# Inverting the delta rule's triangles: 8 by 8 blocks by substitution on VectorE, the last level in quarters

## The chip, the cores and the metric

The kernel runs as one program on one core of a Trainium2 chip. The number that counts is the device time of one execution in microseconds (us). Engines are named as in the profile: PE is TensorE, PEld its weight loads, DVE is VectorE, ACT is ScalarE, POOL is GpSimd, SP is SyncE, which issues the large loads. All arithmetic is float32; one float32 matrix product shows as two MATMUL rows in the trace.

## What is computed

Two layers of a backbone over 256 context and 256 latent tokens. In each layer the columns of one input projection feed three groups of heads (SSD, HGRN2 and gated DeltaNet), each scanned once forward and once backward, and after them comes a mixture of 64 experts. The change is in the gated DeltaNet scan. Its core, cut from the reference:

```python
def _gdn_scan(q, k, v, g, beta, s0):
    gam = jnp.cumsum(to_chunks(g), axis=-1)
    decay = _masked_exp(gam[..., :, None] - gam[..., None, :], incl)
    kb = kc * bc[..., None]
    a_strict = jnp.where(strict, jnp.einsum('bchtk,bchsk->bchts', kb, kc) * decay, 0.0)
    lhs = a_strict + jnp.eye(CHUNK, dtype=a_strict.dtype)
    rhs = jnp.concatenate([vc * bc[..., None], kb * jnp.exp(gam)[..., None]], axis=-1)
    sol = lax.linalg.triangular_solve(lhs, rhs, left_side=True, lower=True, unit_diagonal=True)
```

So each chunk and head needs the inverse of a unit triangular matrix, identity plus A. The kernel works in chunks of 128 tokens, with four DeltaNet heads, so a step inverts four matrices of 128 by 128.

## The kernel before, in words

The scans of a layer run as eight units (`UNITS`): four chunks, each in two directions, in turn. Layer 0 needs the output of all eight; layer 1 needs the outputs of the two latent chunks alone, so that its first four units only carry states on. A unit whose output is needed is called live here (`wanted` in the code, `c in live`). The work of a unit is written out by hand in one loop per engine, each in program order, and semaphores with counts tie the engines together (`wait(name, n, l)`, `then_inc`). There is no scheduler: the order of the code is the order on each engine. In each unit DVE also finishes parts of the unit before it (`hgrn_out`, `hgrn_state`, `scores`, `gdn_end`, `ssd_out`, `ssd_state`) and prepares the next one (`hgrn_scans`, `keys`, `queries`, `hgrn_levels`). `h_levels` copies the products of HGRN's seven levels and its diagonal, in four steps, into place.

The inverse is built by doubling, in seven levels (`LEVELS`). W holds the inverse of the diagonal blocks of the present size, and its transpose. For level j, POOL masks A (in `AT`) to the blocks that join two neighbours (`masked(u, j)`, into one of two buffers `NTm`). PE multiplies it with the inverse so far (semaphore `p_ps`), ACT copies the product to SBUF (`Pm`, `p_sb`), PE multiplies with the inverse again, for both orientations (`q_ps`), and DVE subtracts the result from W (`w_next`, `t_ready`). All of it goes in two halves of two heads. Level 0 needs no second product: `w_first` subtracts from the identity. The last level makes one orientation only. Between the products of the levels PE's loop holds the other products of the unit: `decays` (cumulative sums that are exponentiated to decay matrices), `key_products`, `h_products`, `ssd_outputs`, `ends` and `h_out`. The inverse is used by `values(u)`, at the start of the next unit.

## Time and profile before

| | us |
|---|---|
| median of 3 runs | 2751.1 |
| the three runs | 2750.91, 2751.1, 2753.89 |
| span of the profiled execution | 2753.8 |
| DVE busy in it | 1261.2 |
| PE busy in it | 2452.9 |
| ACT, POOL busy in it | 653.6, 609.6 |

The span of the profiled execution is longer than two of the three runs and 0.1 us shorter than the third, 2753.89, so it stands for that one. The scans of layer 0 run from about 321 to 658 us, those of layer 1 from about 1762 to 2044 us; the rest is input projections, the output projection and the experts, which stream weights from memory. A row of the timeline gives the start of a run of instructions, its length, the engine, the line, what it writes and reads, how many instructions it joins, and in brackets how long the engine sat idle before it and what ended that. A matmul's end is modelled, so a busy PE is not a PE at its peak. "R" and "ring" are two regions of SBUF that hold the scans' tiles; units alternate between them for W and A.

### The profile page before, as it was taken

The numbers are of one execution on the slowest core, as the hardware profiler recorded it, in microseconds if no ns is written. First come the engines' busy times: TensorE is split into PE (matmuls) and PEld (weight loads), VectorE is DVE, ScalarE is ACT, GpSimd is POOL, SyncE is SP. The second block draws the span as 40 slices with busy tenths as digits, with TensorE's granted clock in tenths as the row PEclk, the third lists the DMA queues.
The fourth block names the chain that finished last, engine by engine and source line by source line (L and its number), as shares of the span: only waits on it lengthen the run. The fifth ranks groups of instructions, "written<-read, shape, count | busy, mean of one in ns | idle before, by whom it ended". The sixth has DMA issues, their size and how long they took to land.

```text
span 2753.8 us, 45775 instructions
## 1 busy us (share of the span) xinstructions
PE 2452.9 (89%) x15116; PEld 1641.3 (60%) x15117; DVE 1261.2 (46%) x2828; ACT 653.6 (24%) x1191; POOL 609.6 (22%) x640
## 2 busy tenths in 40 slices
PE   5999888888989999999996898888888999999996
PEld 2437788887745555555554345788876555555553
DVE  4442487877433333333333453467863333333333
ACT  2116342432201111111111214523221111111111
POOL 0000244532002222222221000235320122222221
PEclk9999899999989999999998899999999999999997
DMA  7642200002539999999996352200026899999994
GB/s 264 244 168 80 32 1 1 1 1 67 229 111 349 358 357 350 337 343 340 363 339 194 133 184 61 50 1 1 1 67 263 305 370 369 387 353 367 372 367 158
DMA packets 187953, 574.27 MB, mean 209 GB/s; under 512 B 55774, under 2 KB 99110, under 8 KB 148902
## 3 DMA queue, kind: packets, MB, share of 16 engines
q1 hardware_dynamic: 162982, 520.48, 50.8%
q0 software_dynamic: 24832, 51.97, 8.0%
q8 instruction: 82, 1.34, 0.2%
q14 instruction: 57, 0.47, 0.1%
HBM read 554.89 MB, written 53.15 MB: 221 GB/s over the span
## 4 chain that ended last, share of the span: by engine, by line
PE 62%; DMA 13%; DVE 12%; issue 5%; ACT 4%; POOLq 2%; DVEq 2%; ACTq 1%; POOL 0%; SPq 0%
PE ps L1815 56%; DMA featT<-ffn_rows,idx_in 8%; PE ps L1819 5%; DVE R L1157 3%; DMA R<-ffn_rows,idx_in 3%; ACT R L864 2%; POOLq L776 1%; DMA R<-in_exp_up 1%; DVE R L1436 1%; DVE ring L1157 1%; DVE featT L1157 1%; DVE R L1160 1%; DVEq L1154 1%; ACT L864 1%; DVE h L1157 1%
## 5 line engine op out<-in xcount | busy, mean ns | idle before, releaser
L1815 PE MATMUL ps<-R 128*64 128x256 f32 (+6 forms) x9232 | 1433.8, 379 | 62.9 <-DVEq L1441 16.0
L1815 PEld LDWEIGHTS ps<-R 128*64 128x64 f32 (+2 forms) x9232 | 887.2, 162 | 476.2 <-issue 251.7
L864 ACT ACTIVATE R<-ps 128x256 f32<-128x256 f32 (+3 forms) x395 | 175.4, 444 | 1073.0 <-PE ps L1815 1027.4
L1157 DVE TENSOR_TENSOR R<-R,ps 128x256 f32<-128x256 f32 (+2 forms) x256 | 151.0, 590 | 445.9 <-ACT R L864 367.1
L1815 PE MATMUL ps<-featT,ring 128*128 128x512 f32 (+1 forms) x768 | 312.8, 564 | 0.3 <-issue 0.3
L1815 PEld LDWEIGHTS ps<-featT,ring 128*128 128x128 f32 x768 | 147.0, 195 | 161.4 <-issue 156.5
L1160 DVE TENSOR_SCALAR R<-ps,idx_out 128x512 f32<-128x512 f32 x128 | 96.1, 751 | 271.4 <-PE ps L1815 271.4
L1815 PE MATMUL ps<-ring,R 128*128 128x128 f32 (+2 forms) x1008 | 205.9, 331 | 15.4 <-DVE ring L1157 9.5
L1166 DVE COPY R<-ps 128x512 f32<-128x512 f32 (+2 forms) x280 | 153.8, 549 | 131.4 <-PE ps L1819 101.7
L701 POOL TENSOR_TENSOR R<-ring,lev 128x512 f32<-128x512 f32 x56 | 72.2, 1290 | 614.1 <-DVEq L1398 308.4
L800 POOL DMA_INDIRECT ffn_sum_even<-R,idx_out x64 | 94.5, 1476 | 482.1 <-DVE idx_in L1157 354.9
L800 POOL DMA_INDIRECT ffn_sum_odd<-R,idx_out x64 | 98.3, 1537 | 437.6 <-issue 293.6
L1815 PEld LDWEIGHTS ps<-ring,R 128*128 128x128 f32 x1008 | 161.0, 204 | 41.2 <-issue 28.5
L864 ACT ACTIVATE R<-ps,idx_out 128x512 f32<-128x512 f32 x128 | 88.1, 688 | 383.2 <-PE ps L1815 383.2
L1819 PE MATMUL ps<-ident,featT 128*128 128x128 f32 x864 | 119.2, 282 | 47.2 <-DMA featT<-ffn_rows,idx_in 36.1
L1819 PEld LDWEIGHTS ps<-ident,featT 128*128 128x128 f32 x864 | 94.8, 143 | 88.4 <-DMA featT<-ffn_rows,idx_in 52.8
L769 POOL DMA_INDIRECT featT<-ffn_rows,idx_in x96 | 95.1, 991 | 197.2 <-issue 197.2
L1095 ACT ACTIVATE R<-ps 128x512 f32<-128x512 f32 x128 | 76.4, 597 | 191.9 <-PE ps L1819 191.9
L1819 PE MATMUL ps<-ident,R 128*128 128x128 f32 x616 | 104.0, 286 | 13.5 <-DMA R<-ffn_rows,idx_in 11.2
L1815 PE MATMUL ps<-ring,featT 128*128 128x256 f32 x512 | 114.9, 385 | 1.0 <-issue 1.0
L1815 PEld LDWEIGHTS ps<-ring,featT 128*128 128x128 f32 x512 | 98.6, 194 | 17.4 <-issue 4.0
L701 POOL TENSOR_TENSOR R<-R,lev 128x512 f32<-128x512 f32 x56 | 72.8, 1300 | 115.5 <-PE ps L1815 93.5
(200 smaller groups left out, 1989.3 us busy)
## 6 DMA issues: line engine op xcount, KB each, us to landing
R<-in_exp_gate SPq DMA_DIRECT2D x128, 1024.0 KB, 9.4
R<-in_exp_up SPq DMA_DIRECT2D x128, 1024.0 KB, 19.2
R<-in_exp_down SPq DMA_DIRECT2D x128, 1024.0 KB, 19.3
R<-in_w_mod SPq DMA_DIRECT2D x48, 1024.0 KB, 6.9
ring<-in_w_in SPq DMA_DIRECT2D x30, 1024.0 KB, 5.3
ring<-in_w_out SPq DMA_DIRECT2D x4, 1024.0 KB, 6.8
R<-in_w_out SPq DMA_DIRECT2D x4, 1024.0 KB, 6.4
ffn_sum_odd<-zero SPq DMA_DIRECT2D x6, 512.0 KB, 11.1
```

What stands on the lines that cost most here:

```text
L701: do(G.tensor_tensor(NTm[:, run % 2, :, :], AT[u % 2][:, :, :], lev[:, UNITS[u][1], j, :].unsqueeze(1).to_broadcast([P, HH, P]), ALU.mult) ...
L769: pool.indirect_dma_start(xg[s][0:n, :], None, f_dram, bass.IndirectOffsetOnAxis(idxG[s][0:n, 0:1].bitcast(U32), 0), bounds_check=TOK - 1, ...
L776: wide = pool.value_load(more[0:1, at_], min_val=0, max_val=1)
L800: pool.indirect_dma_start((acc_dram, acc_odd)[s % 2], bass.IndirectOffsetOnAxis(idxS[s][0:n, 0:1].bitcast(U32), 0), oe[s % 2][0:n, :], Non ...
L864: do(C.activation(out_, in_, func, **kw), name)
L1095: do(C.activation(xgT[b][:, 0:4, :].rearrange("p k t -> p (k t)"), ps[:, 0, :], ACT.Identity), "xt_sb")
L1154: dve.drain()
L1157: do(V.tensor_tensor(out_, a, b, op), name)
L1160: do(V.tensor_scalar(out_, a, s1, s2, op0, *(() if op1 is None else (op1,))), name)
L1166: do(V.tensor_copy(out_, in_), name)
L1815: return MM(out_, lhsT, rhs, start=start, stop=stop)
L1819: return nc.tensor.transpose(out_, in_, ident[0:k, 0:k])
```

## The change

Levels 0 to 2 are gone. Instead the inverses of the 8 by 8 diagonal blocks are found by substitution: ACT copies from A the four 32 by 32 diagonal squares (`own_quarters`), POOL masks and folds them so that each row keeps the 8 entries of its own block (`own_blocks`) and spreads these, PE repeats them over the rows of a block with one product (`repeats`), and DVE runs 7 steps of a multiplication and a subtraction on 128 by 4 by (7 to 1) elements, then spreads the result into W's second orientation (`own_inverse`). PE transposes it for the first one (`turn`), and ACT copies that to SBUF. Levels 3, 4 and 5 are as before (`MID` is 3). The last level works on a quarter, 64 by 64, of each matrix: two small products, and ACT copies the result into W with the sign turned. POOL masks three levels instead of seven. Around it steps have moved: on DVE `gdn_end` stands behind the first big subtraction of its unit, `keys` ahead of the third, and `h_levels` and `hgrn_levels` in a row at the unit's end without subtractions between them; on ACT both exponent steps of the next unit (`states`) stand at the end of the unit; on PE `values`, `h_state` and `ssd_scores` come first. Setup makes three small masks (`blk`, `blkq`, `unit8`), with seven more DVE instructions. Semaphores have new counts; `sp_x` and `sp_done` are one.

```diff
+    def own_blocks(u):
+        wait("dq_sb", u + 1, l)
+        do(G.tensor_tensor(dq[:, :, :], dq[:, :, :], blkq[:, :].unsqueeze(1).to_broadcast([P, HH, 32]), ALU.mult))
+        do(G.tensor_tensor(d16[:, :, :], dq[:, :, 0:16], dq[:, :, 16:32], ALU.add))
+        do(G.tensor_tensor(dc[:, :, :], d16[:, :, 0:BLK], d16[:, :, BLK:16], ALU.add))
+        if u:
+            wait("pre_ps", 3 * u, l)
+        do(G.tensor_tensor(dx[:, :, :], dc[:, :, :].rearrange("p q t -> p (q t)").unsqueeze(2).to_broadcast([P, HH * BLK, BLK]),
+                           unit8[:, :].unsqueeze(1).to_broadcast([P, HH * BLK, BLK]), ALU.mult), "nt_ready")
...
+    def own_quarters(u):
+        wait("at_ready", 2 * u + 1, l)
+        if u:
+            wait("nt_ready", (u - 1) * (MID + 1) + 1, l)
+        for b in range(4):
+            own = slice(32 * b, 32 * b + 32)
+            ins = C.activation(dq[own, :, :], AT[u % 2][own, :, own], ACT.Identity)
+        do(ins, "dq_sb")
...
-    def w_first(u):
+    def own_inverse(u):
+        d = UNITS[u][1]
+        cp(dv[:, :, :], unit8[:, :].unsqueeze(1).to_broadcast([P, HH, BLK]))
+        wait("pre_ps", 3 * u + 3, l)
+        rep = ps[:, 1, 2 * P:4 * P].rearrange("p (q t r) -> p q t r", q=HH, t=BLK)
+        for n in range(BLK - 1):
+            r, to = (n, slice(n + 1, BLK)) if d == 0 else (BLK - 1 - n, slice(0, BLK - 1 - n))
+            tt(dt8[:, :, to], rep[:, :, to, r], dv[:, :, r:r + 1].to_broadcast([P, HH, BLK - 1 - n]), ALU.mult)
+            tt(dv[:, :, to], dv[:, :, to], dt8[:, :, to], ALU.subtract)
+        if u >= 2:
+            wait("vn_ps", u - 1, l)
+        tt(W[u % 2][:, 1, :, :]..., dv[:, :, :]..., blk[:, :]..., ALU.mult, "t_ready")
...
-        w_first(u)
         if u:
             hgrn_out(u - 1)
+        own_inverse(u)
+        if u:
             hgrn_state(u - 1)
             scores(u - 1)
-        w_next(u, 1)
-        if u:
-            gdn_end(u - 1)
         gdn_rhs(u)
...
-        w_next(u, 2)
+        w_next(u, 0)
         if u:
+            gdn_end(u - 1)
             ssd_out(u - 1)
+        w_next(u, 1)
         if wanted:
             h_levels(u, 0)
-        w_next(u, 3)
         if u:
             ssd_state(u - 1)
         if more_:
             hgrn_scans(u + 1)
+            keys(u + 1)
+        w_next(u, 2)
...
+        wait("t_ready", (u + 1) * NQ, l)
+        for q in range(HH):
+            ins = mm(ps[hi, 1, q * HD:(q + 1) * HD], AT[u % 2][lo, q, hi], Wu[lo, 0, q, lo])
+        ins.then_inc(S["p_ps"], 1)
...
+        wait("p_sb", (u + 1) * (NP + 1) - 1, l)
+        for q in range(HH):
+            ins = mm(ps[lo, 3, q * HD:(q + 1) * HD], Pm[hi, q, 0:HD], Wu[hi, 1, q, hi])
+        ins.then_inc(S["q_ps"], 1)
```

DVE at the start of unit 1 of layer 0 before the change: `w_first` (`ident` is the identity, `ps` PSUM), `hgrn_out` (the copy to `featT`), `hgrn_state`, `scores`, and the first big subtraction as the 128x512 pair.

```order
L1157 TENSOR_TENSOR R<-ident,ps 128x256 [waits p_ps]
L1157 TENSOR_TENSOR R<-ident,R 128x256
L1166 COPY featT<-ps 128x256 [waits ho_ps]
L1458 SCALAR_TENSOR_TENSOR R<-R,hdec,ps 64x64 [waits hs_ps]
L1458 SCALAR_TENSOR_TENSOR R<-R,hdec,ps 64x64 x3
L1157 TENSOR_TENSOR ps<-ps,tri 128x256 [waits e_ssd,cb_ps]
L1157 TENSOR_TENSOR R<-R,ps 128x1024
L1157 TENSOR_TENSOR R<-R,ps 128x512 [waits q_ps] x2
L1157 TENSOR_TENSOR featT<-featT,ps 128x256 [waits go_ps]
```

DVE at the same place after it: the end of the substitution, its spread over 128x512, and what follows.

```order
L1208 TENSOR_TENSOR R<-ps,R 128x4x2
L1208 TENSOR_TENSOR R<-R 128x4x2
L1208 TENSOR_TENSOR R<-ps,R 128x4
L1208 TENSOR_TENSOR R<-R 128x4
L1208 TENSOR_TENSOR R<-R,blk 128x512
L1520 SCALAR_TENSOR_TENSOR R<-R,hdec,ps 64x64 [waits hs_ps]
L1520 SCALAR_TENSOR_TENSOR R<-R,hdec,ps 64x64 x3
L1208 TENSOR_TENSOR ps<-ps,tri 128x256 [waits e_ssd,cb_ps]
L1208 TENSOR_TENSOR R<-R,ps 128x1024
L1573 SCALAR_TENSOR_TENSOR R<-ps,R 128x64 [waits gks_ps]
```

The subtractions from the identity are gone, `hgrn_out` stands ahead of the substitution, and the first big subtraction with its wait for `q_ps` no longer stands between `scores` and `gdn_rhs`.

PE in unit 1 of layer 0 before, from the end of level 2 to level 3; `tri` is the product of `decays` for the next unit, which waits for DVE's `ssd_out` (`ssd_sb`), and the 128x64 products are HGRN's first step, `h_products(u, 0)`.

```order
L1815 MATMUL ps<-R 128x128 [waits p_sb]
L1815 MATMUL ps<-R 128x128 x3
L1815 MATMUL ps<-R 128x64 [waits gdn_done,r_ready,hl_ready]
L1815 MATMUL ps<-R 128x64 x7
L1815 MATMUL ps<-R 128x128 [waits t_ready,nt_ready]
L1815 MATMUL ps<-R 128x128
L1815 MATMUL ps<-R 128x128 [waits t_ready]
L1815 MATMUL ps<-R 128x128
L1815 MATMUL ps<-tri,ring 128x128 [waits m_ready,ssd_sb,at_ready]
L1815 MATMUL ps<-tri,ring 128x128 x3
```

PE in the same unit after, at the second of the three levels.

```order
L1873 MATMUL ps<-R 128x128 [waits t_ready,nt_ready]
L1873 MATMUL ps<-R 128x128
L1873 MATMUL ps<-R 128x128 [waits t_ready]
L1873 MATMUL ps<-R 128x128
L1873 MATMUL ps<-tri,ring 128x128 [waits m_ready,ssd_sb,at_ready]
L1873 MATMUL ps<-tri,ring 128x128 x3
L1873 MATMUL ps<-R 128x128 [waits p_sb]
L1873 MATMUL ps<-R 128x128 x3
L1873 MATMUL ps<-R 128x128 [waits p_sb]
L1873 MATMUL ps<-R 128x128 x3
L1873 MATMUL ps<-R 128x64 [waits gdn_done,r_ready,hl_ready]
```

The HGRN step now stands behind the level's second products, which stand behind `decays`; before, it stood ahead of both.

ACT at the end of a unit and the start of the next before: the last six copies of products, `kendT`, the exponent of SSD's decays, then `levels_abs` and `levels_exp` (128x1792) with `vn_copy` between.

```order
L864 ACTIVATE X<-ps 128x512 [waits pre_ps]
L864 ACTIVATE R<-ps 128x256 [waits p_ps] x6
L864 ACTIVATE R<-ps 128x256 [waits ke_ps]
L864 ACTIVATE R<-ps 128x1024 [waits ssd_pre]
L864 ACTIVATE R<-R 128x1792 [waits b_ready]
L864 ACTIVATE R<-ps 128x256 [waits vn_ps]
L864 ACTIVATE R<-R 128x1792
L864 ACTIVATE R<-R 128x256
```

ACT at the same place after.

```order
L886 ACTIVATE R<-ps 64x4x64 [waits p_ps]
L1050 ACTIVATE R<-ring 32x128 [waits nt_ready,at_ready]
L1050 ACTIVATE R<-ring 32x128 x3
L886 ACTIVATE R<-ps 64x4x64 [waits q_ps]
L886 ACTIVATE R<-ps 128x256 [waits ke_ps]
L886 ACTIVATE R<-ps 128x1024 [waits ssd_pre]
L886 ACTIVATE R<-R 128x1792 [waits b_ready]
L886 ACTIVATE R<-R 128x1792
L886 ACTIVATE R<-R 128x256
L886 ACTIVATE R<-ps 128x256 [waits vn_ps]
```

`own_quarters` of the next unit (32x128) stands behind the copy of the last level's first quarter product, and `levels_exp` has come ahead of `vn_copy`.

## Rows read from the trace of the kernel before

**Rows 1.** The page: busy tenths of DVE and DMA in 40 slices.

```profile
DVE  4442487877433333333333453467863333333333
DMA  7642200002539999999996352200026899999994
```

**Rows 2.** Busy time by unit: stretch, length, each engine's busy us (instructions), PEclk, DMA, GB/s.

```profile
396.94:438.73 41.79, 36.15 (x324) 33.77 (x323) 34.47 (x77) 15.07 (x33) 20.16 (x26) 1.00 0.01 2
...
568.99:613.81 44.82, 40.76 (x323) 37.93 (x322) 35.23 (x78) 14.84 (x32) 18.89 (x26) 0.89 0.01 2
613.81:648.82 35.01, 31.28 (x281) 29.14 (x280) 22.36 (x42) 11.71 (x26) 15.94 (x23) 1.00 0.06 18
...
1813.39:1840.53 27.14, 23.70 (x189) 21.71 (x188) 17.46 (x45) 8.09 (x21) 10.69 (x9) 1.00 0.01 2
...
1954.18:1999.37 45.19, 40.61 (x322) 37.87 (x321) 34.94 (x78) 14.69 (x32) 18.80 (x25) 0.89 0.01 2
```

**Rows 3.** Timeline, DVE, a live middle unit: `w_first`, first subtraction, `gdn_end`.

```profile
396.94 0.42 DVE L1157 TENSOR_TENSOR ring<-ident,ps 128x256 f32<-128x256 f32 x1
397.44 0.42 DVE L1157 TENSOR_TENSOR ring<-ident,R 128x256 f32<-128x256 f32 x1
...
404.34 0.69 DVE L1157 TENSOR_TENSOR ring<-ring,ps 128x512 f32<-128x512 f32 x1 [1.78 <-PE ps L1815]
405.23 0.69 DVE L1157 TENSOR_TENSOR ring<-ring,ps 128x512 f32<-128x512 f32 x1 [0.21 <-PE ps L1815]
406.57 0.42 DVE L1157 TENSOR_TENSOR featT<-featT,ps 128x256 f32<-128x256 f32 x1 [0.65 <-PE ps L1815]
```

**Rows 4.** Timeline, DVE, small drained instructions elsewhere in the kernel.

```profile
10.32 0.29 DVE L1157 TENSOR_TENSOR lev<-lev,tri 128x128 f32<-128x128 f32 x1
10.68 0.29 DVE L1157 TENSOR_TENSOR lev<-lev,past_ 128x128 f32<-128x128 f32 x1
...
223.97 0.17 DVE L1160 TENSOR_SCALAR amul<-mod 128x16 f32<-128x16 f32 x1
224.22 0.18 DVE L1157 TENSOR_TENSOR amul<-amul,prm 128x16 f32<-128x16 f32 x1
```

**Rows 5.** Timeline, PE: HGRN products, decays of SSD, two transposes, a level's first products.

```profile
389.48 1.16 PE L1815 MATMUL ps<-R 64*128 64x64 f32 x16 [1.34 <-DVEq L1441]
390.58 2.05 PE L1815 MATMUL ps<-tri,ring 128*128 128x128 f32 x16
...
393.36 0.38 PE L1819 MATMUL ps<-ident,R 128*128 128x128 f32 x2
...
398.79 1.06 PE L1815 MATMUL ps<-ring,R 128*128 128x128 f32 x8
```

**Rows 6.** Timeline, ACT (four 128x128, two copies of halves) and POOL (seven HGRN products).

```profile
359.42 1.28 ACT L1014 ACTIVATE ring<-past_,R 128x128 f32<-128x128 f32 x4
360.80 0.85 ACT L864 ACTIVATE R<-ps 128x256 f32<-128x256 f32 x2
...
400.87 3.06 POOL L709 TENSOR_TENSOR R<-R 128x128 f32<-128x128 f32 x7 [4.17 <-ACT R L864]
```

**Rows 7.** Timeline, DVE, a unit of layer 1 without output: subtractions of levels 3 and 6.

```profile
1828.52 0.69 DVE L1157 TENSOR_TENSOR ring<-ring,ps 128x512 f32<-128x512 f32 x1 [2.59 <-PE ps L1815]
...
1839.50 0.94 DVE L1157 TENSOR_TENSOR ring<-ring,ps 128x256 f32<-128x256 f32 x2 [0.94 <-PE ps L1815]
```

**Rows 8.** PE by single us around 445: stretch, length, busy (instructions), granted clock, DMA, GB/s.

```profile
444.00:445.00 1.00, 0.04 (x1) 1.00 0.00 0
...
446.00:447.00 1.00, 1.00 (x7) 0.50 0.00 0
```

**Rows 9.** Timeline, DVE, the end of layer 0's last unit: last subtraction, `hgrn_out`.

```profile
647.07 0.94 DVE L1157 TENSOR_TENSOR R<-R,ps 128x256 f32<-128x256 f32 x2 [2.24 <-PE ps L1815]
648.82 0.42 DVE L1157 TENSOR_TENSOR featT<-featT,ps 128x256 f32<-128x256 f32 x1 [0.81 <-PE ps L1815]
```

**Rows 10.** Timeline, PE, its first instruction.

```profile
22.43 0.37 PE L1819 MATMUL ps<-ident,X 16*128 16x16 f32 x2 [22.43 <-DVEq L1182]
```

More of the change, by code:

```diff
@@ L49 @@
 BW = 256
-RSIZE = 33700
+RSIZE = 33520
 FROW = DM + NE
@@ L248, in build @@
         Pm = cut(HH, P)
+        dq = cut(HH, 32)
+        d16 = cut(HH, 2 * BLK)
+        dc = cut(HH, BLK)
+        dx = cut(HH * BLK, BLK)
+        dv = cut(HH, BLK)
+        dt8 = cut(HH, BLK)
         e7 = cut(LEVELS, 2 * P)
@@ L2075, in _ @@
                     Wu = W[u % 2]
-                    for j in range(LEVELS):
-                        run = u * LEVELS + j
-                        wait("nt_ready", run + 1, l)
+                    lo, hi = (slice(0, HD), slice(HD, P)) if d == 0 else (slice(HD, P), slice(0, HD))
+                    if u:
+                        values(u - 1)
+                        h_state(u - 1)
+                        ssd_scores(u - 1)
+                    wait("t_ready", u * NQ + 1, l)
+                    for hf in range(2):
+                        for q in range(2):
+                            ins = turn(ps[:, 1 + hf, tk(q)], Wu[:, 1, 2 * hf + q, :])
+                        ins.then_inc(S["p_ps"], 1)
@@ new lines, in _ @@
+                    if u:
+                        wait("hgrn_done", u, l)
+                    if u >= 2:
+                        wait("gdn_done", u - 1, l)
+                    if wanted:
+                        for a in range(2):
+                            mm(ps[:, 4, tk(2 + a)], cv[:, 8 + a, tk(c)], Sg[:, d, a, :])
+                    for a in range(2):
+                        ins = mm(ps[:, 4, tk(a)], cv[:, 10 + a, tk(c)], Sg[:, d, a, :])
+                    ins.then_inc(S["gks_ps"], 1)
@@ L2079, in _ @@
+                    for a in range(MID):
+                        run = u * MID + a
+                        wait("nt_ready", u * (MID + 1) + a + 2, l)
                         for hf in range(2):
-                            if j:
-                                wait("t_ready", 2 * (run - 1) + hf + 1, l)
+                            if a:
+                                wait("t_ready", u * NQ + 2 * a + hf, l)
+                            else:
+                                wait("p_sb", u * (NP + 1) + hf + 1, l)
@@ L2105, in _ @@
[L2105 to L2107 removed]
+                        if a == 0 and u:
+                            ends(u - 1)
+                        if a == 1 and more_:
                             wait("at_ready", 2 * u + 2, l)
@@ L2113, in _ @@
                             decays(u + 1, Mg, HH, 6).then_inc(S["pre_ps"], 1)
-                        if j == 6 and not last_step:
-                            if wanted:
-                                wait("h_cp", un * 4, l)
-                            elif u:
-                                wait("gdn_done", u, l)
-                            wait("kend_ready", u + 1, l)
-                            for a in range(2):
-                                ins = turn(ps[:, 5, tk(a)], kend[:, tk(a)])
-                            ins.then_inc(S["ke_ps"], 1)
@@ new lines, in _ @@
+                        for hf in range(2):
+                            wait("p_sb", u * (NP + 1) + 2 * a + hf + 3, l)
+                            for q in range(2):
+                                got, tq = Pm[:, 2 * hf + q, :], Wu[:, 1, 2 * hf + q, :]
+                                mm(ps[:, (3, 0)[hf], tk(q)], tq, got)
+                                ins = mm(ps[:, (3, 0)[hf], tk(2 + q)], got, tq)
+                            ins.then_inc(S["q_ps"], 1)
+                        if a == 0 and u:
+                            ssd_outputs(u - 1)
@@ L2157, in _ @@
[L2157 to L2164 removed]
+                        if a == 2 and wanted:
+                            wait("h_cp", (un - 1) * 4 + 1, l)
+                            h_products(u, 1)
@@ new lines, in _ @@
+                    ins.then_inc(S["q_ps"], 1)
+                    if wanted:
+                        wait("h_cp", (un - 1) * 4 + 3, l)
+                        h_products(u, 3)
+                        wait("m_ready", 3 + 2 * u, l)
+                        wait("at_ready", 2 * u + 4, l) if more_ else wait("ssd_sb", 2 * u, l)
+                        decays(u, Ms, HS, 6).then_inc(S["ssd_pre"], 1)
+                    if not last_step:
+                        if wanted:
+                            wait("h_cp", un * 4, l)
+                        elif u:
+                            wait("gdn_done", u, l)
+                        wait("kend_ready", u + 1, l)
+                        for a in range(2):
+                            ins = turn(ps[:, 5, tk(a)], kend[:, tk(a)])
+                        ins.then_inc(S["ke_ps"], 1)
@@ L2165, in _ @@
+                    if more_:
+                        repeats(u + 1)
+                    h_out(u)
                 values(U - 1)
```

210 lines of the change are left out of this document (94 added, 116 removed).

## The prediction

> **What bounds the kernel now.** I read the 40 slices first. In the two stretches of the scans (slices 6 to 9 and 27 to 30, counted from 1) DMA is idle, DVE is at 6 to 8 tenths, and nothing is loaded ahead [rows 1]; a microsecond won there should move the expert loads behind it by one. Next I cut the scans into units, from one `w_first` to the next [rows 2]. Three kinds matter. Nine live middle units (1 to 6 of layer 0, 4 to 6 of layer 1) take 41.8 us where PE's clock is full, and 43 to 46 where it falls for a while. The last unit of each layer takes 35.0. The units of layer 1 without output take about 27.
>
> In a live middle unit DVE is the bound: 34.5 us busy in 77 merged instructions, with gaps of 0.08 us behind each instruction that drains. Real waits for another engine are only the two of the first big subtraction and the one of `gdn_end`, 1.78 + 0.21 + 0.65 = 2.6 us [rows 3]. PE's 36 us are modelled ends and hold waiting; ACT and POOL are under half [rows 2]. So in these units I count DVE instructions and then look for waits that the new order lays open. In the units without output DVE is busy 17.5 of 27.1 us and waits at nearly every level, 2.59 us at level 3, 0.94 at level 6 [rows 7]: there the chain over PE, ACT and DVE decides. The last unit is between the two: 22.4 us busy of 35.0, and waits at its end [rows 2, 9].
>
> **Live middle units: DVE's instructions.** Removed are `w_first`, four instructions at a pitch of 0.50 (397.44 - 396.94), 2.0 us; two of five pairs of big subtractions, each 2 x (0.69 + 0.08) = 1.55, together 3.1; the last level's pair of 128x256, 0.94 + 0.1 [rows 3, 9]. With the 2.6 us of waits, which stand at a subtraction that is gone and behind it, that is 8.8 us.
>
> Added are 15 small instructions (one spread, 7 multiplications from PSUM, 7 subtractions) and one of 128x512. No instruction of 128 x 4 x k stands in the trace of before. The nearest rows are drained ones of 128x16, which start 0.25 us apart (224.22 - 223.97); drained ones of 128x128 start 0.36 apart (10.68 - 10.32) [rows 4]. The new ones hold 4 to 28 elements, so I take the first: 15 x 0.25 = 3.75, with 0.77 for the last one 4.5 us, and 0.1 for the wait for PE's repeat, 4.6. The bounds are 0.17 each without a gap (3.3 us in all) and 0.36 (6.2).
>
> The Trainium skill speaks against many small steps: "VectorE: DVE Perf Modes", section "The TRN2 errata", says that each instruction pays a fixed latency and advises 512 elements or more, and gives (N + 151) / 0.96 ns for a float32 addition. The 0.18 us at 16 elements [rows 4] agrees with it. As an estimate from that page the substitution would take 3.3 us without gaps, 1.3 us less per unit than the sum above.
>
> **Live middle units: waits.** The cover of each new hand-off, counted from the end of the substitution (T = 0), with an estimated 0.2 us for each step from engine to engine (a second half waits 0.21 for PE [rows 3]):
> - First subtraction. PE transposes four (0.19 each [rows 5]), must then wait for `hgrn_state` (1.35) to multiply with the state, 0.9, then the level's first products, 1.06 [rows 5], `ends` 1.0, and half of the second products, 0.9: first half at about 5.5. ACT's copies, 0.4 each [rows 6], lie beside that. DVE has `hgrn_state`, `scores`, `gdn_rhs` and the `kend` steps, some 6.2 us. Covered.
> - Second subtraction. PE's second products stand behind `decays` (8 rows, 1.0), and these behind the second instruction of `ssd_out`. DVE has 0.8 to 2.8 us left in `ssd_out`; PE needs 0.2 + 1.0 + 0.9 + 0.2. Before, `h_levels(u, 0)` (1.7) lay there too. Wait 1.0.
> - `keys`: `key_products` wait for `ssd_state`, PE needs 1.2 and two hand-offs, DVE has the scan, 1.1. Wait 0.5.
> - The last two `h_levels`: 16 rows of products of 64 rows, 1.16 [rows 5], some longer, and two hand-offs, against 0.85 of `hgrn_levels`; the subtraction that covered it is gone. Wait 0.8.
> - `hgrn_out`: `decays` of SSD (2.05 [rows 5]), two transposes, the repeat and `h_out` end about when DVE's 2.7 us of `hgrn_levels` end. Wait 0.1.
>
> The new units' own blocks are ready in time here: `keys` is done 11 us before the unit's end, ACT's four copies take about 1.3 and POOL's four steps 2.3, from 1.28 for four and 3.06 for seven of 128x128 [rows 6].
>
> Sum: -8.8 + 4.6 + 2.4 = -1.8 us per unit, nine units -16. POOL, with four masks fewer and four small steps more, would collide less with DVE; I give nothing for that.
>
> **Last units.** Three levels of some 4.5 us, then three remaining copies of HGRN, each with its products (1.2 + 0.4 + 1.1), and `h_out`, put `hgrn_out` at about 29.5 instead of 35.0; 1 us is kept for the clock. Two units, -9.
>
> **Units without output.** Here the substitution is on the chain. From its start: 4.6 substitution, transposes and the wait for `hgrn_state` to 6.7, first subtraction 9.1 to 10.8, `gdn_end` to 12.3, `decays` behind it to 13.4, second subtraction to 16.2, `ssd_state` to 18.1, `key_products` and third subtraction to 22.1, first quarter product and its copy to 23.4. Only then does ACT copy the next unit's squares (1.2), POOL fold them (2.3) and PE repeat them (0.5), with hand-offs 27.6 us for the unit, against 27.1 in unit 2 [rows 2] and 0.5 less in unit 1. Unit 0 of layer 1 has the same chain from `keys` on, +1.3. Unit 3 took 31.4, since DVE prepares a live unit there, and should fall to about 28. PE pauses longer, so I add 1.5 us each for its clock: +5 together. Unit 0 of layer 0 I take as equal: the fold and the substitution are paid by two levels fewer.
>
> **Setup.** PE's first instruction waits until 22.43 for DVE's masks [rows 10]. Seven small instructions more, at 0.25 to 0.36 [rows 4], delay it by 2.
>
> **Sum.** -16 - 9 + 5 + 2 = -18 us. The profiled execution took 2753.9, so 2735.9 for it; it is 2.8 above the median of the runs, 2751.1, and for the median I give **2733**.
>
> **The rivals.**
> 1. *The clock.* Around 445 us PE did one instruction in a microsecond, and two later it ran at half the granted clock, 1.2 GHz, for some 3 us [rows 8]. The unit at 568.99 had two such stretches and took 44.8, 3.0 more than one at full clock [rows 2]. After the change PE stands idle in each unit from the end of `ssd_scores` to the end of the substitution, some 3 us, and is thin for 2 more. I expect one such stretch in most live units, at a place where DVE has other work, so that the loss is about what the nine lose on average now, some 1.6 us (their mean is 42.9; the second and the last of them are in [rows 2]). If each unit, the last ones and those without output too, falls twice, at 3.0 + 1.0 each, 16 units cost 40 to 45 us more than my sum: about 2775, **slower**. It decides from 1.4 us per unit over my sum (5.5 + 18 over 16). For it: PE's share falls in every kind of unit. Against: PE has most slack where the pause is. The Trainium skill, "TensorE: Matmul & The Clock Gate", section "HAM oscillation", says that a TensorE which idles between bursts drops to half clock and starts every burst cold; by that rule this rival would be the forecast. The trace so far agrees in part: the pause before 445 did it [rows 8], while the unit at 396.94 pauses in the same places and kept the full clock [rows 2, 3].
> 2. *The hand-offs eat it.* If each wait above is 0.5 us longer and the small steps cost 0.30, a live unit gains nothing; -5 from the last units, +5 and +2 remain: 2748 to 2757, **no change**.
> 3. *Clock full, waits covered.* If the waits come to half and POOL's relief is worth 1 us, live units gain 4 us, and the units without output lose nothing: 2700 to 2712, **faster** by more.
> 4. *The won time doesn't reach the end.* If the expert loads waited for something other than the scans, the result would be 2751 to 2753. DMA starts only behind the scans [rows 1], so this has little for it.
>
> **How the numbers follow.** My forecast, 2715 to 2746, has 0.5; rival 1, 0.16; rival 2 with 4, 0.22; rival 3, 0.12. Runs of this kernel differ by 0.1%, and 0.2%, 5.5 us, is about what can be told from no change. Faster by more than that are the forecast, rival 3 and a little of 2: 0.65. Within it: most of rival 2, 0.19. Slower: rival 1, 0.16. The range of 8 in 10 runs from 2707, inside rival 3, to 2757, the end of rival 2; rival 1 is left out.
>
> **What would show it.** The 15 small instructions at 0.25 us, `own_inverse` at 4.6 in all; no wait at the first subtraction, 1.0 at the second; live middle units near 40 us, last ones near 30, those without output at 28 to 29; PE's first instruction at 24.5. I am wrong if the granted clock falls to half more than once in most units, if `own_inverse` waits for PE's repeat in live units, or if small instructions that read PSUM with a stride cost more than those of 128x16.

## The result, and the profile after

The changed kernel takes 2767.2 us (median of 4 runs, 2765.7 to 2770.6) against 2752.5 for the kernel before on the same chip: 1.0053 times as long, 95% interval 1.0039 to 1.0067. It is **slower by 0.5%**, where a gain of 0.7% was forecast. The profiled execution has a span of 2768.9 us, 15.1 more than before.

Where are the 15 us? I cut both traces at the same two events on DVE: the first of the eight copies that stand ahead of a layer's scans, and the first reduction behind them. PE alone in these stretches, layer 0 and layer 1: length, PE's busy us (instructions), granted clock (1.00 is 2.4 GHz, 0.50 is 1.2 GHz), DMA share, GB/s. Of the kernel before:

```profile
302.48:659.43 356.95, 308.69 (x2587) 0.94 0.03 8
1747.25:2044.90 297.65, 255.88 (x2043) 0.94 0.03 9
```

and of the kernel after:

```profile
304.28:659.74 355.46, 279.88 (x2190) 0.83 0.02 8
1749.81:2056.68 306.87, 230.31 (x1643) 0.79 0.03 9
```

PE has a sixth fewer instructions, and its mean clock falls from 0.94 to 0.83 and 0.79. The scans take 662.3 us instead of 654.6, +7.7. The copies start 1.8 later; in the eleven other kernels below that have the same setup they start between 302.9 and 310.3 us, so this figure alone does not show the setup's 2. The rest of the 15 us, 5.6, lies where no code was changed.

Some units of the kernel after, with all engines (columns as in [rows 2]): two live middle units, a last unit, one without output, and the last live middle unit of layer 1:

```profile
400.87:442.86 41.99, 33.11 (x275) 30.82 (x273) 31.32 (x84) 15.13 (x35) 17.00 (x27) 0.88 0.01 2
442.86:486.21 43.35, 34.90 (x275) 32.57 (x273) 30.71 (x82) 15.83 (x35) 16.98 (x27) 0.84 0.00 1
615.68:649.14 33.46, 28.16 (x230) 26.54 (x229) 19.86 (x48) 10.33 (x24) 11.26 (x19) 0.85 0.01 2
1815.52:1845.90 30.38, 21.42 (x137) 19.05 (x136) 15.96 (x51) 8.53 (x23) 7.09 (x9) 0.78 0.00 1
1968.54:2012.64 44.10, 35.52 (x273) 33.13 (x271) 31.68 (x83) 15.56 (x34) 15.95 (x26) 0.81 0.00 1
```

DVE's work fell as meant, from 34.5 us to 30.7 [rows 2]; the unit did not get shorter. Summed by kind of unit, in us (the first unit of a layer from the copies on; a unit begins with `w_first` before and with the substitution after, so that `hgrn_out` of the unit ahead, 0.5 us, falls on the other side of the cut):

| stretch | before | after | difference | forecast |
|---|---|---|---|---|
| nine live middle units | 386.2 | 389.7 | +3.5 | -16 |
| two last units | 69.9 | 66.9 | -3.0 | -9 |
| layer 1, units 0 to 3 | 124.7 | 131.4 | +6.7 | +5 |
| layer 0, unit 0 | 52.6 | 53.2 | +0.6 | 0 |

DVE in the live unit at 442.86, where it waits now. First the substitution, then the second subtraction, `keys`, the last of the copies in `h_levels`, and `hgrn_out`; in square brackets the idle time ahead of an instruction and what ended it:

```profile
443.12 0.19 DVE L1208 TENSOR_TENSOR R<-ps,R 128x28 f32<-128x28 f32 x1
443.38 0.19 DVE L1208 TENSOR_TENSOR R<-R 128x28 f32<-128x28 f32 x1
...
446.39 0.47 DVE L1208 TENSOR_TENSOR R<-R 128x4 f32<-128x4 f32 x1
446.94 0.92 DVE L1208 TENSOR_TENSOR R<-R,blk 128x512 f32<-128x512 f32 x1
...
462.65 0.69 DVE L1208 TENSOR_TENSOR R<-R,ps 128x512 f32<-128x512 f32 x1 [1.38 <-PE ps L1873]
...
469.99 1.13 DVE L1449 SCALAR_TENSOR_TENSOR ring<-ps,R,X 128x128 f32<-128x128 f32 x4 [1.11 <-PE ps L1873]
...
479.63 0.45 DVE L1498 COPY_PREDICATED R<-lev,ps 128x256 f32<-128x256 int32 x1 [1.18 <-PE ps L1873]
...
485.71 0.42 DVE L1208 TENSOR_TENSOR featT<-featT,ps 128x256 f32<-128x256 f32 x1 [3.22 <-PE ps L1873]
```

The substitution is what was forecast. The waits are not: 3.22 us before `hgrn_out`, where 0.1 was expected, and all of them for PE. Here is PE in the unit before it, in the pause of the substitution and at the unit's end:

```profile
398.88 3.29 PE L1873 MATMUL ps<-R 128*128 128x128 f32 x28
405.83 1.11 PE L1877 MATMUL ps<-ident,ring 128*128 128x128 f32 x4 [3.67 <-DVE ring L1208]
407.11 2.07 PE L1873 MATMUL ps<-R 128*128 128x128 f32 x8 [0.17 <-DVEq L1528]
...
430.43 0.67 PE L1873 MATMUL ps<-ring 64*64 64x64 f32 x8
431.71 1.11 PE L1873 MATMUL ps<-R 64*128 64x64 f32 x16 [0.61 <-DVEq L1503]
432.75 0.94 PE L1873 MATMUL ps<-ring,R 64*64 64x64 f32 x8
435.00 2.08 PE L1873 MATMUL ps<-R 64*128 64x64 f32 x16 [1.31 <-DVEq L1503]
437.01 3.37 PE L1873 MATMUL ps<-tri,ring 128*128 128x128 f32 x16
```

and its granted clock (third value from the end) in four stretches of that unit:

```profile
402.00:405.00 3.00, 0.17 (x2) 1.00 0.02 5
406.00:409.00 3.00, 2.83 (x13) 0.50 0.02 5
426.00:432.00 6.00, 5.39 (x62) 1.00 0.01 3
434.00:439.00 5.00, 4.00 (x25) 0.50 0.00 0
```

The clock falls twice. PE is idle for 3.67 us while DVE substitutes, and runs at 1.2 GHz behind it. At the unit's end PE has short products of 64 rows with gaps of 0.61 and 1.31 us, waiting for DVE, and runs at 1.2 GHz again: 16 rows (8 products) that took 1.11 us at 431.71 take 2.08 at 435.00, and the SSD `decays` 3.37, where they took 2.05 before [rows 5]. Counted us by us, the six live middle units of layer 0 have 14 such falls, against 5 before; all nine have 22, against 9.

The Trainium skill, "TensorE: Matmul & The Clock Gate", section "HAM oscillation", says that a burst of products which follows a long wait, there for a DMA, starts at half clock. The trace agrees at the pause of 3.67 us. At the unit's end the gaps are 0.61 and 1.31 us, and the clock fell there too.

In units without output the substitution itself waits. The four engines at 1815 in the kernel after, as the chain runs: ACT's quarter copy and own squares, POOL's fold, PE's repeat, DVE's first small step:

```profile
1815.56 0.38 ACT L886 ACTIVATE R<-ps 64x256 f32<-64x256 f32 x1 [4.81 <-PE ps L1873]
1816.07 1.26 ACT L1050 ACTIVATE R<-ring 32x128 f32<-32x128 f32 x4
```

```profile
1817.51 0.45 POOL L720 TENSOR_TENSOR R<-R,blkq 128x128 f32<-128x128 f32 x1 [6.87 <-ACT R L1050]
```

```profile
1819.74 1.22 PE L1873 MATMUL ps<-R,blk 128*128 128x256 f32 x2 [2.71 <-POOL R L725]
```

```profile
1820.99 0.19 DVE L1208 TENSOR_TENSOR R<-ps,R 128x28 f32<-128x28 f32 x1 [5.30 <-PE ps L1873]
```

DVE stands 5.30 us, most of which the forecast had in its chain of 27.6; the unit took 30.4, at a clock of 0.78.

### The profile page after: what moved, and what is told of

Read it like the earlier page. It is cut to its first block, busy times and chain, and to the rows that moved or that the text cites. A ratio compares the mean times of both kernels' runs of the same rounds, so it can differ in the third digit from the quotient of the medians.

```text
span 2768.9 us, 44295 instructions
## 1 busy us (share of the span) xinstructions
PE 2405.6 (87%) x14316; PEld 1591.1 (57%) x14317; DVE 1219.5 (44%) x2931; ACT 660.2 (24%) x1223; POOL 560.5 (20%) x640
## 4 chain that ended last, share of the span: by engine, by line
PE 66%; DMA 11%; DVE 10%; issue 5%; DVEq 2%; POOLq 2%; ACT 2%; ACTq 1%; SPq 0%; POOL 0%
PE ps L1873 60%; DMA featT<-ffn_rows,idx_in 8%; PE ps L1877 6%; DVE R L1208 3%; DMA R<-ffn_rows,idx_in 1%; DVE R L1498 1%; DMA R<-in_exp_up 1%; POOLq L798 1%; ACT R L886 1%; DVE R L1211 1%; DVEq L1205 1%; DVE h L1208 1%; DMA R<-ffn_sum_even 1%; POOLq L669 1%; ACTq L883 1%
## 5 line engine op out<-in xcount | busy, mean ns | idle before, releaser
L1873 PE MATMUL ps<-R 128*64 128x256 f32 (+7 forms) x8848 | 1413.7, 390 | 65.9 <-DVEq L1503 23.2
L1873 PEld LDWEIGHTS ps<-R 128*64 128x64 f32 (+3 forms) x8848 | 869.2, 167 | 479.3 <-issue 258.5
L886 ACT ACTIVATE R<-ps 128x256 f32<-128x256 f32 (+3 forms) x339 | 153.4, 453 | 1038.0 <-PE ps L1873 923.2
L1873 PE MATMUL ps<-featT,ring 128*128 128x512 f32 (+1 forms) x768 | 319.4, 574 | 0.3 <-issue 0.3
L1208 DVE TENSOR_TENSOR R<-R,ps 128x256 f32<-128x256 f32 (+2 forms) x208 | 122.2, 588 | 430.8 <-ACT R L886 373.3
L886 ACT ACTIVATE R<-ps,idx_out 128x512 f32<-128x512 f32 x128 | 88.0, 687 | 386.2 <-PE ps L1873 386.2
L1873 PE MATMUL ps<-ring,R 128*128 128x128 f32 (+3 forms) x688 | 145.9, 347 | 7.7 <-ACT R L886 3.3
L1877 PE MATMUL ps<-ident,R 128*128 128x128 f32 x648 | 113.1, 293 | 39.1 <-DVE R L1208 28.4
L720 POOL TENSOR_TENSOR R<-R,blkq 128x128 f32<-128x128 f32 x16 | 9.1, 571 | 642.1 <-ACT R L1050 642.1
L1873 PEld LDWEIGHTS ps<-ring,R 128*128 128x128 f32 (+1 forms) x688 | 114.1, 206 | 28.6 <-issue 19.0
L1877 PEld LDWEIGHTS ps<-ident,R 128*128 128x128 f32 x648 | 72.0, 146 | 59.9 <-DVE R L1208 30.1
```

The costliest lines, as they stand in the source:

```text
L886: do(C.activation(out_, in_, func, **kw), name)
L1208: do(V.tensor_tensor(out_, a, b, op), name)
L1873: return MM(out_, lhsT, rhs, start=start, stop=stop)
L1877: return nc.tensor.transpose(out_, in_, ident[0:k, 0:k])
```

## The experiments

Three theories were set against each other. The **clock theory**: TensorE at half clock makes PE late at the places where DVE waits. The **hand-off theory**: the new waits are there at any clock, through the order of the work. And the **own path**: the chain over ACT, POOL and PE in units without output. In the first theory a PE that is kept busy with products that nobody reads must make the kernel faster; in the others it must not.

All twelve, in us. "Scans" is the sum of the two stretches defined above, in the one profiled execution of each kernel; the clocks are those of layer 0 and layer 1. Ratios are to the kernel before on the same chip.

| kernel | median | ratio, 95% interval | scans | clock |
|---|---|---|---|---|
| before | | 1 | 654.6 | 0.94, 0.94 |
| after | 2767.2 | 1.0053 (1.0039 to 1.0067) | 662.3 | 0.83, 0.79 |
| a1: after, spare products in the pause | 2752.9 | 0.9999 (0.9987 to 1.0011) | 648.3 | 0.88, 0.90 |
| a2: after, spare products at the end | 2742.5 | 0.9960 (0.9947 to 0.9973) | 637.5 | 0.90, 0.83 |
| a3: after, own squares earlier | 2766.0 | 1.0036 (1.0022 to 1.0051) | 658.3 | 0.83, 0.81 |
| a4: a1, a2 and a3 together | 2728.2 | 0.9893 (0.9866 to 0.9921) | 623.7 | 0.94, 0.92 |
| b1: before, spare products | 2747.7 | 0.9987 (0.9974 to 1.0000) | 644.2 | 0.97, 0.97 |
| b2: after, last level whole | 2754.5 | 1.0008 (0.9992 to 1.0024) | 649.1 | 0.87, 0.85 |
| c3: b2, spare products, own earlier | 2737.0 | 0.9947 (0.9927 to 0.9968) | 631.4 | 0.93, 0.94 |
| c1: after, decays moved | 2738.7 | 0.9947 (0.9930 to 0.9963) | 637.8 | 0.85, 0.82 |
| b3: a4, third spare place | 2731.7 | 0.9926 (0.9909 to 0.9942) | 625.6 | 0.94, 0.95 |
| b4: a4, decays moved | 2707.6 | 0.9846 (0.9827 to 0.9864) | 608.0 | 0.95, 0.93 |
| c2: b4, SSD decays earlier | 2726.7 | 0.9901 (0.9881 to 0.9921) | 620.2 | 0.90, 0.91 |
| d1: c2, spare products, `h_out` first | 2715.2 | 0.9861 (0.9836 to 0.9886) | 609.8 | 0.92, 0.94 |

**a1 and a2, the clock at its two places.** The helper writes into a half bank that nobody reads:

```diff
+    def keep(n):
+        for _ in range(n):
+            mm(ps[:, 2, 2 * P:3 * P], ident[:, :], ident[:, :])
...
     ssd_scores(u - 1)
+    keep(14)                      # a1
     wait("t_ready", u * NQ + 1, l)
...
     if more_:
+        if not wanted:
+            keep(10)              # a1
         repeats(u + 1)
...
     if wanted:
+        keep(2)                   # a2
         wait("h_cp", (un - 1) * 4 + 2, l)
         h_products(u, 2)
...
     if wanted:
+        keep(6)                   # a2
         wait("h_cp", (un - 1) * 4 + 3, l)
         h_products(u, 3)
```

> The changed kernel with 14 spare 128x128 products on PE in the pause of the substitution, and 10 more ahead of the repeats in units without output (their results are not used). Clock theory (the loss comes from TensorE at half its granted clock): the fall behind the substitution is gone; PE has slack there in live units, so 0.5 us each for nine, and some 3 us for each of four units without output: 2767 - 16 = 2751, between 2745 and 2757. Hand-off theory (the loss is in waits that are there at any clock): 2765 to 2772.

> The changed kernel with 2 and 6 spare 128x128 products on PE at the end of each live unit, where it waits for VectorE between the products of 64 rows. Clock theory: the decays take 2.05 us instead of 3.4 and the last products of 64 rows 1.1 instead of 2.1, the wait of 2.3 to 3.2 us before hgrn_out goes: 2.2 us for each of nine live units and 1.5 for two last ones, 2767 - 23 = 2744, between 2738 and 2752. Hand-off theory: the products stand in the way of PE's own, 2767 to 2775.

Both totals came out as the clock theory said: 2752.9 and 2742.5. Work that nobody needs takes 14.0 and 24.8 us out of the scans. The parts of a1's total did not: the four units without output, which were to give 12 us, gave 2.9, the live middle units 8.4 instead of 4.5, and the last units 2.9 where nothing was expected. That total is right by luck. Of a2's 24.8, the nine live middle units gave 17.8 (expected 19.8) and the two last ones 4.3 (expected 3). PE at the end of a live unit in a2, and `hgrn_out` behind it on DVE:

```profile
428.24 1.60 PE L1873 MATMUL ps<-ident 128*128 128x128 f32 x12
429.91 1.16 PE L1873 MATMUL ps<-R 64*128 64x64 f32 x16
431.00 2.05 PE L1873 MATMUL ps<-tri,ring 128*128 128x128 f32 x16
```

```profile
435.03 0.42 DVE L1208 TENSOR_TENSOR featT<-featT,ps 128x256 f32<-128x256 f32 x1
```

The products of 64 rows take 1.16 instead of 2.08, the decays 2.05 instead of 3.37, and the wait before `hgrn_out` is gone. The mean live middle unit fell from 43.3 to 41.3.

**a3, the own path.** ACT's `own_quarters(u + 1)` is moved ahead of the quarter copy:

```diff
+    if u + 1 < U:
+        own_quarters(u + 1)
     wait("p_ps", (u + 1) * NP, l)
     f(Pm[hi, :, 0:HD], ...)
-    if u + 1 < U:
-        own_quarters(u + 1)
     wait("q_ps", (u + 1) * NQ, l)
```

> The changed kernel with ACT's copy of the next unit's own squares moved ahead of the quarter copy. No spare products. Hand-off theory: the wait of 5.3 us for PE's repeat in units without output falls by some 2.5 us in four units, nothing is lost in live ones: 2757, between 2754 and 2761. Clock theory: the pause of PE only moves to another place, 2763 to 2767.

2766.0, the figure of the clock theory, but the units say something else. Units 1 and 2 of layer 1 got shorter as the hand-off theory said, from 29.8 and 30.4 to 26.8 and 27.2, at a granted clock of 0.87, and the wait for the repeat fell from 5.30 to 1.93; all four units without output gained 6.0 together. The live ones grew, to 43.5 in the mean, so that the scans gained 4.0, and the whole gained a microsecond that the intervals do not tell from none. So in units without output the own path costs time by itself, and the total hides it.

**a4, all three.**

> The spare products of both places and the earlier copy of the own squares together. If clock and own path are two separate costs, their gains add: 2767 - 16 - 23 - 6 = 2722, between 2712 and 2735, faster than the kernel before by 1%. If one cost covers the other, or neither is the cause: 2745 or more.

2728.2. The gains of a1 and a2 seem to add: 662.3 - 14.0 - 24.8 is 623.5, and the scans take 623.7. By kind of unit it is not so simple: those without output gained 7.0, of which a1 had 2.9, so a3's move does show there, and the live ones gained 22.9 where a1 and a2 have 26.2 together. A live middle unit at full clock, a last unit and one without output of a4, all engines:

```profile
358.71:397.75 39.04, 34.51 (x319) 32.31 (x317) 30.61 (x80) 15.52 (x35) 17.07 (x27) 1.00 0.01 1
601.43:631.31 29.88, 28.81 (x274) 27.19 (x273) 20.06 (x47) 10.92 (x24) 11.13 (x19) 1.00 0.00 1
1794.18:1820.59 26.41, 22.11 (x184) 20.34 (x184) 16.03 (x51) 8.54 (x23) 7.34 (x10) 1.00 0.01 2
```

At a granted clock of 1.00 a live unit and a last one have the lengths of the prediction, near 40 and near 30; this live unit is the only one of a4's nine that kept the full clock, and their mean is 40.8. The unit without output is under the forecast's 27.6, but with a3's move in it. In a1, which has the forecast's order, the same unit took 28.6 at full clock (PE alone):

```profile
1811.25:1839.82 28.57, 22.38 (x185) 1.00 0.00 1
```

**b1, the same medicine for the kernel before.** In its live units 3 spare products behind the scores, 6 ahead of the wait for `vn_sb`, 4 ahead of the decays of level 3, into bank 0.

```diff
     ssd_scores(u - 1)
+    if wanted:
+        keep(3)
...
+    if wanted:
+        keep(6)
     wait("vn_sb", u, l)
...
+    if wanted:
+        keep(4)
     wait("at_ready", 2 * u + 2, l)
```

> The kernel before with spare 128x128 products on PE in its live units: 3 behind the scores, 6 ahead of the wait for ACT's copy of the values, 4 ahead of the decays. Clock theory: the seven falls in its live units go, the mean live unit comes from 42.9 to 41.8 us: 2752 - 10 = 2742, between 2737 and 2747; the substitution with spare products (2728) then stays 14 us ahead. Rival (the spare products help any kernel by the same amount, the substitution is a loss in itself): 2728 or less.

The scans lost 10.4 us as expected, the medians only some 3.5 (2747.7, just outside my bounds). Part of the difference is that the profiled execution of the kernel before was 2.8 above its median; the rest stays open. Spare products thus take 10.4 us off the scans of the kernel before, and 38.8 off those of the kernel after (a1 and a2 together), 28.4 more. The forecast for the scans was -20, they came to +7.7, so it missed by 27.7. The two figures are close by chance: the -20 held 8 us for the clock already (1 for each last unit, 1.5 for each of four units without output), so that by this reckoning the clock explains some 20 of the 27.7. The rest is the waits of the order (b4 and c1 below).

**b2 and c3, the last level whole again.** `MID` becomes 4, the quarter products and their copies go, and VectorE subtracts the last level as before; in b2 ACT copies the own squares behind the last level. That leaves the substitution alone.

```diff
-MID = LEVELS - 1 - L0
+MID = LEVELS - L0
...
+    masked(u, 3)                  # POOL
...
+    w_next(u, 3)                  # VectorE, the transposed half alone
```

> The changed kernel with the highest level whole again, as in the kernel before (products of 128 rows, its subtraction on VectorE), the substitution kept. If the fall at a unit's end comes from the products of 64 rows: the wait before hgrn_out goes (-2.2) and the pair of subtractions comes back (+1.1), -1.1 for nine live units, and half a microsecond is lost in four units without output: 2757, between 2752 and 2762. If the fall at the end is there with whole products too: +1.1 for nine, +1.5 for two last units and +2 for four without output, 2788, between 2775 and 2795.

> The substitution with the whole highest level (2754) plus the spare products in the pause and 6 at the unit's end, and the earlier own squares. If quarters and substitution are both gains at a held clock, this lies between the version with quarters and spares (2728) and the kernel before: -14 as in the changed kernel, 2740, between 2735 and 2746. If the quarters are a loss in themselves: under 2726.

b2 takes 2754.5. The end of a live unit on PE there, and `hgrn_out`:

```profile
438.76 1.16 PE L1875 MATMUL ps<-R 64*128 64x64 f32 x16 [0.84 <-DVEq L1504]
439.85 2.05 PE L1875 MATMUL ps<-tri,ring 128*128 128x128 f32 x16
```

```profile
445.19 0.42 DVE L1205 TENSOR_TENSOR featT<-featT,ps 128x256 f32<-128x256 f32 x1
```

With whole products between them the fall at the end does not come, and `hgrn_out` does not wait. The two kernels with and without quarters cross over: without spare products the quarters lose 13 us (2767.2 against 2754.5), with them they win 9 (2728.2 against 2737.0); in neither pair do the intervals of the ratios overlap.

**b3, b4 and c1: the second subtraction.** In a4 a wait was left there. DVE in the live unit of a4 where it is longest (in five of the nine it is 0.61 + 0.20):

```profile
457.89 0.69 DVE L1208 TENSOR_TENSOR R<-R,ps 128x512 f32<-128x512 f32 x1 [1.92 <-PE ps L1873]
459.60 0.69 DVE L1208 TENSOR_TENSOR R<-R,ps 128x512 f32<-128x512 f32 x1 [1.02 <-PE ps L1873]
```

PE had stood idle for 2.2 us ahead of `decays` there, and the granted clock behind it is 0.57 in the mean (456 to 460). b3 fills that gap with 8 spare products; b4 moves the `decays(u + 1, Mg, ...)` that wait there for `ssd_out` behind the level's second products; c1 does the same in the kernel after, with no spare products.

```diff
-    if a == 1 and more_:
-        wait("at_ready", 2 * u + 2, l)
-        if u:
-            wait("ssd_sb", 2 * u - 1, l)
-        wait("m_ready", 2 + 2 * u, l)
-        decays(u + 1, Mg, HH, 6).then_inc(S["pre_ps"], 1)
...                                # behind the level's second products
     if a == 1:
+        if more_:
+            wait("at_ready", 2 * u + 2, l)
+            if u:
+                wait("ssd_sb", 2 * u - 1, l)
+            wait("m_ready", 2 + 2 * u, l)
+            decays(u + 1, Mg, HH, 6).then_inc(S["pre_ps"], 1)
```

> The version with both spare places and the earlier own squares (2728), with 8 more spare products ahead of the next unit's decays, where its trace still shows a fall in six units. Clock theory: the two waits at the second subtraction fall from 2.9 us together to some 1.5: 1 us for each of nine units, 2719, between 2714 and 2724. Rival: that wait is ssd_out's, not the clock's, 2726 to 2732.

> The version with both spare places and the earlier own squares (2728), with the next unit's decays moved behind the second products of that level, so that these no longer stand behind ssd_out; no further spare products. If the order causes the wait at the second subtraction: 1.9 + 1.0 us fall to under 0.5, while keys come some 0.7 later: -1.5 for nine units, 2714, between 2708 and 2721. If the clock causes it: 2724 to 2732.

> The changed kernel with the next unit's decays moved behind the second products of that level and nothing else: no spare products. If order and clock are two separate costs, the 20.7 us that this move gave with spare products come here too: 2767 - 21 = 2746, between 2741 and 2751. If the clock decides whether an order pays: 2758 to 2767.

b3 gained nothing (2731.7), as its rival said: the waits at the second subtraction come to 14 us in its nine live units, against 13 in a4. Here the order was the cause. b4 took 2707.6, and c1 2738.7, 28.5 less than the kernel after, at nearly the same low clock; both are somewhat better than my bounds. In b4 the level's products run through on PE, the decays come behind them, and the pair of subtractions stands without a wait:

```profile
444.47 8.07 PE L1873 MATMUL ps<-R 128*128 128x128 f32 x64
452.66 1.13 PE L1873 MATMUL ps<-tri,ring 128*128 128x128 f32 x8
```

```profile
453.42 1.47 DVE L1208 TENSOR_TENSOR R<-R,ps 128x512 f32<-128x512 f32 x2
```

So the hand-off theory is true too, at one place. Of the nine live units of the kernel after, the waits of more than 0.25 us at big subtractions come to 17.2 us (1.9 each); in c1 to 4.1. Part of that is the clock again: five of the nine wait some 0.9 to 1.6 us at the third subtraction, behind a fall in mid-unit, and in c1 only one does.

**c2 and d1: work of its own in place of spare products.** c2 moves the SSD decays (16 rows, 2.05 us) to where the 6 spare ones stood, ahead of the last products of 64 rows. d1 adds 7 spare products behind those, and `h_out` ahead of the transposes and the repeat.

```diff
     if wanted:
-        keep(6)
-        wait("h_cp", (un - 1) * 4 + 3, l)
-        h_products(u, 3)
         wait("m_ready", 3 + 2 * u, l)
         wait("at_ready", 2 * u + 4, l) if more_ else wait("ssd_sb", 2 * u, l)
         decays(u, Ms, HS, 6).then_inc(S["ssd_pre"], 1)
+        wait("h_cp", (un - 1) * 4 + 3, l)
+        h_products(u, 3)
+        keep(7)                   # d1
+        h_out(u)                  # d1
...
         repeats(u + 1)
-    h_out(u)                      # d1
```

> The fastest version so far (2707.5) with the unit's own SSD decays (16 products, 2.05 us) moved ahead of the last products of 64 rows, in the place of the 6 spare products there: work of its own keeps PE busy. hgrn_out waits 0.95 us in a live unit now, 1.9 in a last one: these go, 0.9 for nine units and 1.9 for two, 2695, between 2690 and 2701. Rival: the last products of 64 rows come later by 0.4 and h_levels waits for them, 2704 to 2711.

> The version with the SSD decays moved ahead of the last products of 64 rows (2726.7), in which PE stood idle 1.53 us behind these products and the clock fell at the end of four units: 7 spare products now fill that idle time, and h_out stands ahead of the two transposes and the repeats, not behind them. If the lost spare products were what cost it 19 us against the version before it (2707.5), and the wait before hgrn_out comes from what stands between the last copy and h_out: 2707.5 - 0.9 for nine units = 2699, between 2692 and 2704. If only the clock comes back: 2704 to 2710. If the 19 us came from elsewhere: above 2715.

c2 missed by 32 us: 2726.7, slower than b4 by 19 (15 by the ratios, since the two ran on different chips), 12 of them in the scans: 6.4 in live middle units and 5.7 behind the last ones. PE at the end of one of its live units, and `hgrn_out`:

```profile
469.75 1.16 PE L1873 MATMUL ps<-R 64*128 64x64 f32 x16 [0.21 <-DVEq L1503]
472.44 0.44 PE L1877 MATMUL ps<-ident,R 128*128 128x128 f32 x2 [1.53 <-DVEq L1503]
472.71 0.68 PE L1873 MATMUL ps<-R,blk 128*128 128x256 f32 x2
473.18 6.18 PE L1873 MATMUL ps<-R 128*128 128x128 f32 x28
```

```profile
475.88 0.42 DVE L1208 TENSOR_TENSOR featT<-featT,ps 128x256 f32<-128x256 f32 x1 [1.98 <-PE ps L1873]
```

The 0.95 us that `hgrn_out` waited in b4 did not hang on the decays. PE waits 1.53 for DVE's last copy, and only then come transposes, repeat and `h_out`. With the decays moved ahead, that idle time is bare, and the clock falls behind it: 28 rows take 6.18 us, which took 3.29 at 398.88 above. In d1 `hgrn_out` waits no more in eight of nine live units, and the scans are back at 609.8; but six of the nine then wait 1.9 to 2.5 us at `keys` instead of the usual 1.1, behind a fall at another place. 2715.2 is a miss as well: it lies in the range set for "the 19 us came from elsewhere", though the scans, 1.8 us longer than b4's, say that most of what was lost there came back. Its profiled execution is 9.5 us longer than b4's, and for the part outside the scans I have no explanation. The intervals of b4's and d1's ratios overlap.

The lowest median is b4's, 2707.6 us, **1.5% faster than the kernel before** and 2.2% faster than the changed one.

## Why the prediction was wrong

The mechanism was listed, as rival 1, and given 0.16. Point by point:

- **DVE's instructions, -8.8 + 4.6: right within 0.4.** The small steps start 0.26 to 0.24 us apart, as taken from [rows 4]. `own_inverse` takes 5.0 instead of 4.6 (442.86 to 447.95, less a gap): its last two steps run beside POOL's products, which start at 446.33, and take 0.47 and 0.92 instead of 0.17 and 0.69. Strided reads of PSUM cost nothing extra. The wait for PE's repeat comes in one live unit of nine, the first of layer 1 (1.27).
- The Trainium skill, "VectorE: DVE Perf Modes", section "The TRN2 errata", gives a formula from which 0.186 us is an estimate for a step of 28 elements. The trace agrees: 0.19, with 0.07 more until the next one starts.
- **POOL's relief, given nothing: some 1.7 us per live unit.** The instructions that both kernels have take that much less on DVE, in the mean of nine: ten of 128x256, for example, take 5.1 instead of 5.9. The final addition of `ssd_out` in the same live unit, before beside a product of POOL and after without one (that all of the 1.7 us come from POOL is not shown):

```profile
502.57 1.21 DVE L1157 TENSOR_TENSOR featT<-featT,R 128x512 f32<-128x512 f32 x1
502.19 1.04 POOL L742 TENSOR_TENSOR R<-R 128x512 f32<-128x512 f32 x1 [0.26 <-issue]
```

```profile
503.12 0.69 DVE L1208 TENSOR_TENSOR featT<-featT,R 128x512 f32<-128x512 f32 x1
```

Priced in, it would have put the forecast for the scans some 15 us lower and its miss at some 43: the clock and the waits cost more than the length of the units shows.
- **First subtraction covered: right** within 0.7. **Second, 1.0: right as a wait** (0.61 + 0.20 in six of nine, 1.2 in the mean), but the order that makes it costs more: c1, without it, is 2.1 us shorter per live unit, since everything behind it on PE comes earlier too. **Third subtraction:** no wait was forecast; five of nine wait 0.9 to 1.6. **`keys` 0.5:** measured 1.11 in seven of nine. **Last `h_levels` 0.8:** 0.35 + 1.18, and 0.34 + 0.52 where the clock holds (a4). **`hgrn_out` 0.1:** 2.4 in the mean of nine, 0.95 where the clock holds.
- **The clock: the step that failed.** I wrote that the one fall which I expected in most live units would lie where DVE has other work, so that it would cost about what the nine lost anyway. There were two in five of the nine live units and three in four. The one behind the pause is indeed mostly covered: a1 took 0.9 us off a live unit. The other lies at the unit's end, where PE has only short products and each answers DVE; I had listed these products (1.16 each) and their waits, and had not asked what they do to the clock. It costs 2.0 (a2). In the sum the clock thus stood at nothing in live units and at 8 us elsewhere, beyond what the kernel before loses; spare products show 28.4. The price of rival 1, 4 us on each of 16 units, was too high: a1 and a2 took off 38.8, 2.4 each. Over my sum the clock is some 20 us, 1.3 for each of 16, about at the rival's deciding point, 1.4; the waits of the order brought the miss to 1.7 for each. That the result came out as slow as 2767, near the rival's 2775, is in part luck.
- **Last units, -9: right at a held clock** (29.88 in a4, forecast 29.5), -3.0 as it was; the 1 us kept for the clock was 3.6 (33.46 - 29.88).
- **Units without output, +5: +6.7**, near, but by luck: unit 0 of layer 1 was shorter by 3.5, units 1 to 3 longer by 10.2. (The cut puts the wait for the repeat, 5.3 us, at the start of a unit.) Unit 3 was to fall to 28 and took 35.3; 34.7 in a4, at a clock of 0.95, so that one is not the clock, and was simply wrong. In units 1 and 2 the clock costs less than I gave it: a1 brought them from 0.77 and 0.78 to 0.94 and 1.00, and they lost 0.3 and 1.8 us; a3's move took off 2.9 and 3.2.
- **Setup +2: right** (PE's first instruction at 24.56 instead of 22.43 [rows 10]).
- **Rest, 0:** +5.6 in the profiled execution. This stays open: in the other kernels, with the same code there, the time outside the scans lies between 2097 and 2109 us in no order that I see.

With spare products in both kernels, the change is a gain: a4's scans are 20.5 us shorter than b1's, of which a3's move has some 4. That this equals the -20 of the forecast is luck, too: without the 8 us for the clock the forecast was -28. By kind of unit a4 against b1 has -6.7 in the live middle ones (forecast -16), -11.5 in the last ones (forecast -11 without the clock), -0.3 in those without output and -2.0 in the first unit of layer 0. So the last units were right; the live ones came 9 us short of it, and b4's move took 13.6 off them.

## What to carry to other kernels

When work is moved from TensorE to another engine and the path through TensorE gets thinner, price the granted clock at each place where PE then waits or has only short products, and look at who waits for it there; the fall behind which another engine had work cost 0.9 us here, the one at the end of a hand-off chain 2.0. Try spare products in such gaps early: if they make the kernel faster, the clock was part of the bound. Compare such a trial with its forecast by kind of unit, and not by the total alone: a1's total here came out right with parts that did not. And read the order of each in-order queue separately: one step that waits for another path (here `decays` for `ssd_out`) held back products that were ready, at either clock.

## What was not expected of the hardware

- Products that nobody reads made the kernel 14 to 25 us faster, and the rows behind them ran at the higher clock; but they are worth only what waits behind them. In the kernel before they raised the clock of the scans from 0.94 to 0.97 and took off 10.4 us of 654.6; in b3 the scans take 625.6 against 623.7, at clocks no lower.
- PE can be at full clock through a stretch that is nearly empty (402 to 405: two instructions, 1.00) and at half through the busy one behind it (406 to 409: 0.50), so the price of a pause is paid by what comes after it.
- A small VectorE step beside POOL's products took 0.47 us instead of 0.17.
